# Retention values centred per head and kept channel by channel, the early modulation units folded at once, and paired folds

### What does this kernel compute?

```python
mod = silu(c) @ ada_w + ada_b            # (1, 6144): shift, scale, gate, twice
h = rms_norm(x, norm_mix_g) * (1 + scale_m) + shift_m
proj = h @ w_in                          # (256, 3584): q k v g b_gate c_gate h_conv, 512 each
y_ret = retention(rotary(q), rotary(k), v)          # 8 heads of 64
mu = mean(y_ret, per head); var = mean((y_ret - mu)**2, per head)
y_ret = silu(g) * (y_ret - mu) * rsqrt(var + 1e-5) * beta_ret
conv = causal_conv3(c_gate * h_conv) + conv_b
y_conv = rms_norm(b_gate * conv, per group of 64) * beta_conv
x = x + gate_m * (concat(y_ret, y_conv) @ w_out)
h = rms_norm(x, norm_ffn_g) * (1 + scale_f) + shift_f
x = x + gate_f * hier_moe(h, ...)        # 4 groups of 8 experts, top 1 group, top 2 experts
out = rms_norm(x, norm_final_g)
```

### What does the change do?

- The values are centred on their way out of PSUM: `center_v` subtracts from each token's v its mean over the head's 64 elements, so y has mean zero in each head.
- `apply_v` takes v as the stationary side and the weighted scores as the moving one; y comes with channels on the partitions, two heads of a pair in the two halves of the partitions. It is neither centred nor turned any more.
- The variance of y is a product with `conv_groups` (1/64 within each half of 64 partitions), as for the conv half.
- v is projected ahead of g; g has channels on the partitions and is done in four blocks, put between scores, `apply_v` and group means. VectorE gates y in two halves, and the silu is taken there together with the root.
- Modulation units 0 to 3 are folded right after their product, the turns of x stand behind units 0 and 1; units 6 and 7, and 8 and 9, are folded as a pair in eight products.

```diff
-    used = ("q", "k", "h", "c", "b", "g", "v")
+    used = ("q", "k", "h", "c", "b", "v", "g")
...
+        y_ret, y_root, g_work = (ap.rearrange("p t (m s) -> p (t m) s", s=S) for ap in (q_rot, k_rot, g_silu))
...
-            return yT_ret_half[:, k, :] if k < CT4 else qT[:, k - CT4, :]
+            return y_ret[:, k, :] if k < CT4 else qT[:, k - CT4, :]
...
             sp.wait_ge(weighted_ready, H)
-            sp.wait_ge(g_ready, 1)
             load_first_gate(1)
...
-            sp.wait_ge(pv_done, H)
+            sp.wait_ge(pv_done, 1)
             sp.wait_ge(yT_conv, 1)
             load_first_gate(3)
...
+            def fold_pair(u):
+                pe.wait_ge(part_read, u + 2)
+                pe.wait_ge(fold_read, u)
+                both = part[:, :, :].rearrange("p a c -> p (a c)")
+                for j in range(KD):
+                    last = mm(ps_fold[:, j:j + 1], both[:, j::KD], ones[:, 0:1], start=True, stop=True)
+                last.then_inc(fold_done, 2)
+
...
+            def channel_block(name, dst, m):
+                w = unit(("win", column_sets.index(name)))
+                for j in range(KD):
+                    last = mm(dst[:, m * S:(m + 1) * S], w[:, j, m * P:(m + 1) * P], hT[:, j, :],
+                              start=(j == 0), stop=(j == KD - 1))
+                return last
...
-            def apply_v(h):
-                w = weighted[h]
-                y0 = ps_q[:, h * DH:(h + 1) * DH]
-                y1 = ps_q[:, RW + h * DH:RW + (h + 1) * DH]
-                mm(y0, w[:, 0:P], v_sb[:, 0, h * DH:(h + 1) * DH], start=True, stop=True)
-                mm(y1, w[:, P:S], v_sb[:, 0, h * DH:(h + 1) * DH], start=True, stop=False)
-                mm(y1, w[:, S:S + P], v_sb[:, 1, h * DH:(h + 1) * DH], start=False, stop=True).then_inc(pv_done, 1)
...
+            def apply_v(m):
+                for h in (2 * m, 2 * m + 1):
+                    lo = 64 * (h % 2)
+                    mm(ps_q[lo:lo + 64, m * S:(m + 1) * S], v_sb[:, 0, h * DH:(h + 1) * DH], weighted[h][:, 0:S],
+                       start=True, stop=False)
+                for h in (2 * m, 2 * m + 1):
+                    lo = 64 * (h % 2)
+                    last = mm(ps_q[lo:lo + 64, m * S + P:(m + 1) * S], v_sb[:, 1, h * DH:(h + 1) * DH],
+                              weighted[h][:, S:S + P], start=False, stop=True)
+                return last
+
+            def group_means(src, done):
                 for i in range(2):
                     last = mm(ps_s[:, i * 512:(i + 1) * 512], conv_groups[:, :],
-                              b_sb[:, 2 * i:2 * i + 2, :].rearrange("p m s -> p (m s)"), start=True, stop=True)
-                last.then_inc(convms_done, 1)
-
-            ada(0)
-            for u in range(1, 4):
+                              src[:, 2 * i:2 * i + 2, :].rearrange("p m s -> p (m s)"), start=True, stop=True)
+                last.then_inc(done, 1)
+
+            for u in range(4):
                 ada(u, partials(u))
-                fold_unit(u - 1)
-                if u >= 2:
-                    last = turn_x(u - 2, TT, banks(2, 4))
-            last.then_inc(xT_done, 1)
-            fold_unit(3)
+                if u < TT:
+                    last = turn_x(u, TT, banks(2, 4))
+                    if u == TT - 1:
+                        last.then_inc(xT_done, 1)
+                fold_unit(u)
...
             pe.wait_ge(k_ready, 2 * TT)
             win_channels("c", ps_q)
-            fold_unit(6)
             pe.wait_ge(qT_ready, 1)
             turn(k_rot, kT_done)
             pe.wait_ge(h_read, 1)
             win_channels("b", ps_p)
-            fold_unit(7)
+            fold_pair(6)
             pe.wait_ge(kT_ready, 1)
             scores(0)
             scores(1)
             pe.wait_ge(u_ready, 1)
-            win_tokens("g", ps_q, between=lambda: (scores(2), scores(3)))
+            win_tokens("v", ps_q, between=lambda: (scores(2), scores(3)))
             scores(4)
             scores(5)
-            fold_unit(8)
+            pe.wait_ge(b_ready, 1)
+            channel_block("g", ps_p, 0)
             scores(6)
             scores(7)
-            pe.wait_ge(b_ready, 1)
-            win_tokens("v", ps_p, between=conv_means)
-            fold_unit(9)
-            pe.wait_ge(g_read, 1)
+            channel_block("g", ps_p, 1).then_inc(g_first, 1)
+            pe.wait_ge(convsq_ready, 1)
+            pe.wait_ge(weighted_ready, H)
+            group_means(b_sb, convms_done)
             pe.wait_ge(v_ready, 2)
-            for h in range(H):
-                apply_v(h)
+            for m in range(CT4):
+                last = apply_v(m)
+            last.then_inc(pv_done, 1)
+            channel_block("g", ps_p, 2)
+            pe.wait_ge(ysq_ready, 1)
+            pe.wait_ge(convroot_ready, 1)
+            group_means(y_root, gnvar_done)
+            channel_block("g", ps_p, 3).then_inc(win_done, 1)
+            fold_pair(8)
...
+            pe.wait_ge(gnroot_ready, 1)
             project_conv(0, 0)
             project_conv(0, 1)
-            pe.wait_ge(centered, 1)
+            pe.wait_ge(y_copied, 1)
             project_conv(1, 0)
-            pe.wait_ge(yret_ready, 1)
-            pe.wait_ge(fold_read, 10)
-            for m in range(CT4):
-                for t in range(TT):
-                    last = nc.tensor.transpose(ps_yT[:, m * S + t * P:m * S + (t + 1) * P],
-                                               q_rot[:, t, m * P:(m + 1) * P], ident[:, :])
-            last.then_inc(yretT_done, 1)
             project_conv(1, 1)
-            pe.wait_ge(yT_ret, CT4)
+            pe.wait_ge(yret_ready, 2)
             project_ret(0)
             project_ret(1)
...
-            act.wait_ge(win_done, win_turn["g"])
-            nc.scalar.activation(g_silu, tokens(ps_q), ACT.Exp, scale=-1.0).then_inc(g_exp, 1)
-            nc.scalar.copy(g_raw, tokens(ps_q)).then_inc(g_read, 1)
-            act.wait_ge(v_first, 1)
-            nc.scalar.copy(v_sb[:, 0], ps_p[:, 0:RW]).then_inc(v_ready, 1)
+            act.wait_ge(g_first, 1)
+            nc.scalar.activation(g_work[:, 0:2, :], channels(ps_p)[:, 0:2, :], ACT.Exp, scale=-1.0).then_inc(g_exp, 1)
             act.wait_ge(convms_done, 1)
             nc.scalar.activation(b_sb, channels(ps_s), ACT.Sqrt, bias=eps_col[:, 0:1]).then_inc(convroot_ready, 1)
-            act.wait_ge(win_done, win_turn["v"])
-            nc.scalar.copy(v_sb[:, 1], ps_p[:, RW:2 * RW]).then_inc(v_ready, 1)
-            act.wait_ge(centered, 1)
-            nc.scalar.activation(k_rot, q_rot, ACT.Square).then_inc(centered_sq, 1)
-            act.wait_ge(gnvar_ready, 1)
-            nc.scalar.activation(groups[:, 2, :], groups[:, 1, :], ACT.Sqrt, bias=eps_col[:, 1:2],
-                                 scale=1.0 / DH).then_inc(gnroot_ready, 1)
-            act.wait_ge(yretT_done, 1)
-            for m in range(CT4):
-                nc.scalar.activation(yT(m), ps_yT[:, m * S:(m + 1) * S], ACT.Copy,
-                                     scale=small_cols[:, m:m + 1]).then_inc(yT_ret, 1)
+            act.wait_ge(pv_done, 1)
+            nc.scalar.copy(y_ret, channels(ps_q)).then_inc(y_copied, 1)
+            act.wait_ge(y_copied, 1)
+            nc.scalar.activation(y_root, y_ret, ACT.Square).then_inc(ysq_ready, 1)
+            act.wait_ge(gnvar_done, 1)
+            nc.scalar.activation(y_root, channels(ps_s), ACT.Sqrt, bias=eps_col[:, 1:2]).then_inc(gnroot_ready, 1)
+            act.wait_ge(win_done, win_turn["g"])
+            nc.scalar.activation(g_work[:, 2:4, :], channels(ps_p)[:, 2:4, :], ACT.Exp, scale=-1.0).then_inc(g_exp, 1)
...
+            def fold_pair_out(u):
+                dve.wait_ge(fold_done, u + 2)
+                tt(modcol[:, {6: 2, 8: 3}[u], :], ps_fold[:, 0:KD], mod_bias[:, u // 2, :], ALU.add).then_inc(fold_read, 2)
+
...
-            fold_read_out(6)
...
             ada_sums(7)
-            fold_read_out(7)
+            fold_pair_out(6)
...
@@ -1200,18 +1204,24 @@
             ada_sums(8)
             weigh(2)
             weigh(3)
-            ada_sums(9)
+
+            def center_v(t):
+                heads = slice(t * H, (t + 1) * H)
+                src = ps_q[:, t * RW:(t + 1) * RW].rearrange("p (h f) -> p h f", f=DH)
+                step(v.tensor_reduce(groups[:, 0, heads], src, AX.X, ALU.add))
+                step(ts(groups[:, 1, heads], groups[:, 0, heads], 1.0 / DH, None, ALU.mult))
+                tt(v_sb[:, t].rearrange("p (h f) -> p h f", f=DH), src,
+                   groups[:, 1, heads].unsqueeze(2).broadcast_to([P, H, DH]), ALU.subtract).then_inc(v_ready, 1)
+
+            dve.wait_ge(v_first, 1)
+            center_v(0)
             weigh(4)
             weigh(5)
-            fold_read_out(8)
+            dve.wait_ge(win_done, win_turn["v"])
+            center_v(1)
             weigh(6)
             weigh(7)
-
-            dve.wait_ge(g_exp, 1)
-            step(ts(g_silu, g_silu, 1.0, None, ALU.add))
```

(80 more changed lines are left out.)

### Where does the old version spend its time?

How to read it: one execution, slowest core, us unless ns; L and a number is a source line. 1 busy time by engine, 2 the same in 40 slices (tenths; PEclk the granted TensorE clock), 3 DMA queues, 4 the chain that set the end, 5 groups by cost and what they waited for, 6 DMA issues and landing times.

```text
span 670.0 us, 6559 instructions
## 1 busy us (share of the span) xinstructions
PE 491.7 (73%) x2683; PEld 232.2 (35%) x2683; DVE 199.8 (30%) x335; ACT 63.1 (9%) x131; POOL 12.9 (2%) x56
## 2 busy tenths in 40 slices
PE   2899999999997984585675548657744965783574
PEld 0454788558454541141132114113211411241121
DVE  1055647784856422021110202021120202112002
ACT  3131010120122110010000001000000100011002
POOL 3020000000001000000000000000000000000000
PEclk9779999997899897798679789767978877697888
DMA  9999994886479499999999999999999999999994
GB/s 312 387 300 386 326 350 152 310 317 247 157 309 397 170 422 422 422 422 422 422 420 420 421 422 421 422 423 418 423 422 422 421 422 422 420 423 422 421 406 163
DMA packets 53840, 247.93 MB, mean 370 GB/s; under 512 B 5667, under 2 KB 5691, under 8 KB 29758
## 3 DMA queue, kind: packets, MB, share of 16 engines
q1 hardware_dynamic: 53822, 247.68, 92.4%
HBM read 246.63 MB, written 1.05 MB: 370 GB/s over the span
## 4 chain that ended last, share of the span: by engine, by line
DMA 47%; PE 44%; SPq 4%; DVE 3%; issue 1%; ACT 1%; DVEq 0%; ACTq 0%
DMA ring<-in_expert_w_up 19%; DMA late_gate<-in_expert_w_down 14%; DMA arena<-in_expert_w_gate 10%; PE ps L558 9%; PE ps L757 7%; PE ps L571 6%; PE ps L784 5%; PE ps L658 4%; PE ps L744 3%; DMA ring<-in_ada_w 3%; PE ps L548 2%; DMA arena<-in_expert_w_down 2%; PE ps L750 2%; SPq L443 1%; PE ps L533 1%
## 5 line engine op out<-in xcount | busy, mean ns | idle before, releaser
L757 PE MATMUL ps<-ring,arena 128*32 128x512 f32 x768 | 157.6, 791 | 108.1 <-issue 66.5
L757 PEld LDWEIGHTS ps<-ring,arena 128*32 128x32 f32 x768 | 41.5, 140 | 221.7 <-issue 221.6
L784 PE MATMUL ps<-late_gate,arena 128*32 128x512 f32 x480 | 68.2, 719 | 39.8 <-DMA late_gate<-in_expert_w_down 31.7
L757 PE MATMUL ps<-arena 128*32 128x512 f32 x256 | 72.6, 722 | 0.0
L558 PE MATMUL ps<-ring,late_gate 128*128 128x512 f32 x128 | 58.3, 612 | 1.7 <-ACT late_gate L924 1.7
L784 PEld LDWEIGHTS ps<-late_gate,arena 128*32 128x32 f32 x480 | 18.8, 128 | 83.9 <-issue 82.3
L1378 DVE TENSOR_SCALAR arena<-arena 128x512 f32<-128x512 f32 x8 | 3.4, 427 | 139.0 <-ACT arena L1005 139.0
L571 PE MATMUL ps<-late_gate,ring 128*128 128x256 f32 x192 | 41.9, 379 | 0.0
L1391 DVE TENSOR_TENSOR arena<-ps,gate_ffn 128x1024 f32<-128x1024 f32 x7 | 8.6, 1225 | 107.2 <-PE ps L784 107.2
L571 PEld LDWEIGHTS ps<-late_gate,ring 128*128 128x128 f32 x192 | 36.3, 190 | 5.3 <-issue 0.5
L1082 DVE SCALAR_TENSOR_TENSOR part<-ring,cvec,part 128x512 f32<-128x512 f32 x48 | 36.1, 752 | 1.7
(11 more groups left out here) (226 smaller groups left out, 345.6 us busy)
## 6 DMA issues: line engine op xcount, KB each, us to landing
ring<-in_expert_w_up SPq DMA_DIRECT2D x32, 2048.0 KB, 32.5
late_gate<-in_expert_w_down SPq DMA_DIRECT2D x30, 2048.0 KB, 14.6
ring<-in_expert_w_gate SPq DMA_DIRECT2D x16, 2048.0 KB, 17.9
arena<-in_expert_w_gate SPq DMA_DIRECT2D x16, 2048.0 KB, 22.3
ring<-in_ada_w SPq DMA_DIRECT2D x12, 2048.0 KB, 11.9
ring<-in_w_in SPq DMA_DIRECT2D x7, 2048.0 KB, 11.4
ring<-in_w_out SPq DMA_DIRECT2D x2, 2048.0 KB, 9.8
ring<-in_expert_w_down SPq DMA_DIRECT2D x4, 512.0 KB, 15.7
```

The lines of the kernel that those rows point to most:

```text
L757: last = mm(dst[SLOTS * k:SLOTS * (k + 1), :], xgT[:, j, SLOTS * k:SLOTS * (k + 1)], w[2 * h + k // 2][:, k % 2, jj, :], start=(j == 0), s ...
L784: last = mm(ps_xy[SLOTS * k:SLOTS * (k + 1), n * 512:(n + 1) * 512], hidT[:, j, SLOTS * k:SLOTS * (k + 1)], w(k), start=(j == 0), stop=(j ...
```

### How long did it take before?

| what | value |
|---|---|
| median of 3 runs | 673.21 us (671.49 to 675.83) |
| the profiled execution | 671.8 us, span 670.0 us |
| busy: PE, DVE, ACT | 491.7 us (73%), 199.8 us (30%), 63.1 us (9%) |
| all loads and stores | 247.93 MB, mean 370 GB/s |
| GB/s in the slices from 234 us to 636 us | 418 to 423 |
| PEclk, slices 1 to 13 of 40 (16.75 us each) | 9 7 7 9 9 9 9 9 9 7 8 9 9 |
| chain that ended last | DMA 47%, PE 44%, DVE 3% |

### What did the forecast say?

TensorE, never idle from 41 us to 197.7 us, was taken as the bound: 8 us, 4 us and 0.87 us saved, 1.7 us added, 11 to 12 us in sum; VectorE gives back 2 us. Net 9.8 us: 663.5 us, range 659 to 668.

### Did it help?

The edit saved 0.6% of the run time.

The changed kernel takes 667.99 us in the median of 7 runs (666.19 to 670.27), the kernel before, measured with it, 671.56 us (670.27 to 675.83): the ratio is 0.994 with a 95% interval of 0.9914 to 0.9966. It is faster by about 3.6 us, where 9.8 were forecast.

What follows compares the result with a forecast made beforehand.

Steps and rivals of the forecast that it cites:

- the heads together with the clock behind them: TensorE, eight heads of values and the projections behind them: fewer, wider products and a warmer clock save 8 us.
- The values: TensorE, eight heads of values: 16 products, two heads side by side, take 3 to 4 us instead of 10.2.
- The second product of group means: TensorE: a further product of group means is added, costing about 1.7 us.
- the turns of y: TensorE: turning y back is no longer needed, which saves 0.87 us.
- The paired folds: TensorE, modulation units 6 to 9: two paired folds replace four of 2.01 us, saving 4 us.
- The warmer clock: TensorE, twelve projections behind the heads: 12.22 us, about 1.9 us over the later pace, counted within the 8 us saved.
- The early folds: First modulation units: folding at once brings nothing; a 1.66 us gap is filled, two 0.7 us copies return; end near 39.4 us.
- The end on VectorE: VectorE, reciprocals, gating, last two modulation units: done some 6 us after the first residual wants them; 2 us lost.

### Why was the prediction wrong?

The forecast was 663.5 us, 9.8 us less than before, from 11 to 12 us saved on TensorE between its projections and 2 us given back by VectorE. Measured were 667.99 us against 671.56 us, 3.6 us less. That 667.99 us still lies at the edge of the stated range of 659 to 668 us is luck: the kernel before had 673.21 us when the range was set.

The main cause of the gain is the channel layout: with the modulation folded as in the kernel before, the layout alone took 669.56 us against 673.60 us (ratio 0.9955, 0.9929 to 0.998; the whole change 0.994), and the eight heads of values fell from 10.2 to 2.75 us on TensorE. The main cause of the shortfall is that TensorE was done only 5.4 us earlier in the profiled executions, where the terms of the forecast add up to 11.2 us. Two terms make up the difference: the paired folds brought 0.9 us instead of 4, and the heads together with the clock behind them 4.8 us instead of 8. Where the clock did not fall ahead of the output projection, VectorE's chain of gating, the sums of the last two modulation units, residuals and norm set the end in place of TensorE.

**The values, right.** Eight heads were forecast at 3 to 4 us instead of 10.2, two side by side in the halves of the partitions. They took 2.75 us, a little less. The second product of group means cost 1.72 us and the turns of y went with 0.87 us, as forecast.

**The paired folds, the step that failed.** "Two paired folds replace four of 2.01 us: 4 us" took the price of a fold as that of eight products, whatever their weights. A pair took 3.59 us of the path, so 7.18 us replaced 8.04: 0.9 us saved, and with the folds one by one again the kernel took 668.40 us, not to be told from 667.99. The price lies in loading the weights, and it goes by columns and by stride: 216 ns for 64 strided columns in the kernel before and 335 ns for 128, both at a granted clock of 1.00, and 192 ns for 128 neighbouring ones. With the sums written so that the columns are neighbours, the pair took 1.84 to 1.95 us and the kernel 665.31 us. The rows that could have warned stood in the profile of the kernel before. These are its weight loads of a projection and of the folds of units 6 to 9, with the busy time and the mean ns of one:

```profile
L571 PEld LDWEIGHTS ps<-late_gate,ring 128*128 128x128 f32 x192 | 36.3, 190 | 5.3 <-issue 0.5
...
L548 PEld LDWEIGHTS ps<-ones,part 128*64 128x64 f32 x64 | 8.0, 216 | 1.5 <-issue 1.4
```

The 128 neighbouring columns of a projection took 190 ns and the 64 strided ones of a fold 216 ns, and the loads were busy for 8.0 us in four folds, 2.0 us in each: the whole of a fold is its weight loads. The Trainium skill, in "SBUF — State Buffer", section "Door 1: The DMA port swizzle", says that SBUF is read in lines of 16 bytes and that each step to a new line costs extra; every eighth float is a new line each time, and the 335 against 192 ns agree with it.

**The warmer clock, the other step that failed.** It was counted that the slow products behind the heads, about 1.9 us, would be won back. TensorE does keep its full clock through the heads now (granted 1.00, where it was 0.50 before), but it was granted 0.50 elsewhere: the first half of v took 8.76 us instead of 7.06 and the first half of the output projection 16.84 us instead of 13.98. The clock was at 1.00 while the pair ahead of v ran; ahead of the output projection it fell within the pair. These places are not a matter of the fold's length alone: with neighbouring columns, and so short pairs, the half of v was slow as well (8.71 us), with single folds the slow stretches lay behind the folds of units 6 and 8, and in two of the profiled variants (the one with neighbouring columns and the one with a root called early, below) the output projection was not slow behind a pair. What decides where the clock falls stays open; a fall cost 0.9 to 2.9 us in the row behind such a fold.

**The early folds, right in the sum, wrong in a step.** They were forecast to bring nothing, since two exposed copies of 0.7 us come back for the wait of 1.66 us, and the last of these folds was to end near 39.4 us as before. The copies were exposed (0.71 us each), and with the first four units folded in the old order the kernel took 667.98 us, no different. But in the profiled execution the last early fold ended at 37.60 us, as the products of the four units took 12.0 us instead of 13.6. The first projection started 1.8 us earlier and took 0.8 us longer; with the early folds its start lay anywhere from 37.10 to 40.43 us, so this 1.0 us is luck.

**The end on VectorE, right in kind and short by a term.** That VectorE would be the later engine was forecast, with 2 us. In a run that adds one tiny square root of ScalarE behind its last exponential of g, the clock stayed up over the output projection: TensorE was done at 189.77 us and the last residual began at 192.23, after VectorE's gating, sums and residuals from the fold at 162.30, interrupted only by ScalarE's steps of the norm (1.12 us). It ended 3.8 us after TensorE, where it was 1.8 us in the kernel before: these are the 2 us. Missed was ScalarE's table: the last function ahead of the second norm's root is now an exponential, so 1.28 us of loading stands between squares and root; with that root called early VectorE's wait there fell from 2.40 to 1.12 us (666.11 us, ratio 0.9921, within the noise of the whole change). The Trainium skill, in "ScalarE: Activation LUTs", section "What ACT_TABLE_LOAD costs", gives 1283 ns for such a load, and the trace agrees. With the table on the way the last residual ended 32.5 to 32.6 us after VectorE took out the last fold in the four profiled executions in which VectorE was the later engine, whenever TensorE was done; in the changed kernel's own, slowed by the clock, TensorE was the later one by 0.8 us. Moving only the addition that takes out the last fold behind the gating, which fills an idle time of 5.38 us, took the kernel to 665.01 us (ratio 0.9894, 0.986 to 0.9929); in its profiled execution the clock had fallen and TensorE set the end, so that the gain comes from VectorE's chain is likely but not shown.

Put together for the profiled executions, TensorE's last projection: heads -7.5, slower first half of the output projection +1.0, folds -0.9, slow v +1.7, turns -0.9, means +1.7, early part and q -1.0, g in blocks +0.5, in sum -5.4 us. The table takes 1.28 us of it on the way to the last residual: -4.1 us there. From there the end follows: the span is 5.5 us shorter in the profiled executions, 1.4 us of it from the gather of the experts' tokens, which ran at a higher clock (granted 0.69 and 5.39 us instead of 0.55 and 6.75); why is not shown. The profiled execution of the changed kernel is its fastest, and the median gained 3.6 us.

### What carries over to other kernels?

Price a product with few moving columns by its weight load, and look up that load in a row with the same number of columns and the same stride; merging two products into one with twice the columns saves only what is not proportional to them. When a stage is shortened on one engine, write down the other engine's chain behind the last hand-over too (here 32.6 us of VectorE behind the last fold), and look there for an early wait for something that is needed only later. When the order of functions on ScalarE changes, see which table is loaded last before the next root or exponential on the path.

### What was not expected of the hardware?

A load of 128 float32 columns took 335 ns with a stride of eight numbers and 192 ns without, at the same granted clock of 1.00. At 0.50 the strided load still took 335 ns, while a load of neighbouring columns took 340 instead of 190 ns. VectorE's steps that wrote and read their 512 numbers with a stride of 128 took 1.1 us instead of 0.75. The granted clock fell to 0.50 in one execution and not in another of kernels that do the same up to there: b behind the single fold of unit 6 took 13.82 us in the kernel before and 14.74 us with the layout alone.
